# Differential attention in a stage of its own, and the second out-projection begun inside the scan

### Which function is being tuned?

```python
def diff_attention(q, k, v, lam, slopes):
    ...
    def block(start):
        qb = lax.dynamic_slice_in_dim(q, start, Q_BLOCK, axis=3)
        s = jnp.einsum('bhcqd,bhckd->bhcqk', qb, k).astype(jnp.float32) * scale
        ...
        s = s - slopes[None, :, None, None, None] * dist
        s = jnp.where(dist >= 0, s, -jnp.inf)
        p = jax.nn.softmax(s, axis=-1)
        p = p[:, :, 0] - lam * p[:, :, 1]
        return jnp.einsum('bhqk,bhkd->bhqd', p.astype(v.dtype), v)
    ...
def ssd_mixer(...):
    ...
    y = y.reshape(b, l, D_SSM)
    return rmsnorm(y * jax.nn.silu(z.astype(jnp.float32)), norm_w)
    ...
def second_block(...):
    ...
    y_ssm = ssd_mixer(z, xbc, dt_raw, ...)
    y_attn = window_attention_2(q, k, v, attn_sink[i])
    mix = jnp.concatenate([y_ssm.astype(x.dtype), y_attn.astype(x.dtype)], axis=-1) @ w_out[i]
    x = x + rmsnorm(mix, norm_mix_post[i])
    h = rmsnorm(x, norm_mlp_pre[i])
    f = jnp.square(jax.nn.relu(h @ w_up[i])) @ w_down[i]
    x = x + rmsnorm(f, norm_mlp_post[i])
```

### What does the change do?

Differential attention leaves the shared `attention_stage` for a `diff_stage` of its own. The first maps stand in a ring of four tiles and the second maps in a ring of three; scores go three units ahead and biases and exponentials two; all chunks are copied by ScalarE; the units alternate between long query tiles (4 to 7) and short ones (3 to 0). In the second block, `mix_mlp_stage` now calls the scan and hands it the loads of three z tiles, the gain and seven weight tiles, and the high parts of these weights with one square root behind them on ScalarE; z has five buffers in place of two; the regions of the weights and of the transposed y change places in SBUF. The orders of the out-projection's first half change too, and the transposes of the next tile stand inside the product of this one.

```diff
@@ -1554,6 +1339,177 @@
...
+def diff_stage(nc, sem, mem, C, qT, k_hi, k_lo, dv, o_diff, psum2, psum, x_kb, pt_kb, stat_kb, old):
...
+    H = DIFF_HEADS
+    units = []
+    for a, b in ((4, 3), (5, 2), (6, 1), (7, 0)):
+        for h in range(H):
+            units += [(a, h), (b, h)]
+    NU = len(units)
+    AR, BR = 4, 3
+    xa = [mem.at("dxa", kb, [P, SEQ], F32) for kb in x_kb[0:AR]]
+    xb = [mem.at("dxb", kb, [P, SEQ], F32) for kb in x_kb[AR:AR + BR]]
+    pt = [mem.at("dpt", pt_kb + 2 * i, [P, 4, P], F32) for i in range(4)]
+    st = mem.at("dst", stat_kb, [P, 4, 16], F32)
+    s_ready, m_ready, e_ready, p_ready = sem("di_s"), sem("di_m"), sem("di_e"), sem("di_p")
+    t_ready, copied, o_ready, o_done, chain = sem("di_t"), sem("di_copied"), sem("di_o"), sem("di_od"), sem("di_chain")
...
+    def place_x(s):
+        u, i = divmod(s, 2)
+        return xb[u % BR] if i else xa[u % AR]
...
+            def scores(u):
+                t, h = units[u]
+                for s in (2 * u, 2 * u + 1):
+                    m = 2 * h + s % 2
+                    if freed[s] >= 0:
+                        pe.wait_ge(m_ready, freed[s] + 1)
+                    for c in range(0, keys(u), 512):
+                        n = min(512, keys(u) - c)
+                        nc.tensor.matmul(score_bank(s, c, n), qT[:, m, tile(t)], k_hi[:, m, c:c + n], start=True, stop=False)
+                        last = nc.tensor.matmul(score_bank(s, c, n), qT[:, m, tile(t)], k_lo[:, m, c:c + n], start=False,
+                                                stop=True)
+                    last.then_inc(s_ready, 1)
+            def transposes(u):
+                pe.wait_ge(p_ready, u + 1)
+                for c in of_unit[u]:
+                    _, k, n = chunks[c]
+                    if c >= 2:
+                        pe.wait_ge(copied, c - 1)
+                    for i in range(n):
+                        last = nc.tensor.transpose(psum[4 + c % 2][:, tile(i)], xa[u % AR][:, tile(k + i)], C["ident"][:])
+                    last.then_inc(t_ready, 1)
...
+            for u in range(3):
+                scores(u)
+            for u in range(NU):
+                if u + 3 < NU:
+                    scores(u + 3)
+                transposes(u)
+                if u >= 1:
+                    values(u - 1)
+            values(NU - 1)
...
+            def exp(u):
+                for s in (2 * u, 2 * u + 1):
+                    act.wait_ge(m_ready, s + 1)
+                    nc.scalar.activation(place_x(s)[:, 0:keys(u)], place_x(s)[:, 0:keys(u)], ACT.Exp,
+                                         bias=st[:, 0, s % 16:s % 16 + 1], scale=-1.0,
+                                         accum_out=st[:, 1, s % 16:s % 16 + 1]).then_inc(e_ready, 1)
+
+            def copies(u):
+                for c in of_unit[u]:
+                    _, k, n = chunks[c]
+                    act.wait_ge(t_ready, c + 1)
+                    if c >= 4:
+                        act.wait_ge(o_ready, chunks[c - 4][0] + 1)
+                    nc.scalar.activation(pt[c % 4][:, 0:n, :], psum[4 + c % 2][:, 0:n * P].rearrange("p (k q) -> p k q", k=n),
+                                         ACT.Copy).then_inc(copied, 1)
+
+            exp(0)
+            exp(1)
+            for u in range(NU):
+                if u >= 1:
+                    copies(u - 1)
+                if u + 2 < NU:
+                    exp(u + 2)
+            copies(NU - 1)
+
+        @block.vector
+        def _(dve):
+            ch = Chain(dve, chain)
+
+            def bias_min(u):
+                t, h = units[u]
+                n = keys(u)
+                for s in (2 * u, 2 * u + 1):
+                    dve.wait_ge(s_ready, s + 1)
+                    if s % 2 == 0 and u >= AR:
+                        dve.wait_ge(t_ready, of_unit[u - AR][-1] + 1)
+                    if s % 2 and u >= BR:
+                        dve.wait_ge(p_ready, u - BR + 1)
+                    nc.vector.tensor_tensor_reduce(out=place_x(s)[:, 0:n], in0=score_bank(s, 0, n),
+                                                   in1=C["dist"][:, SEQ - n:], scale=-4.0 ** -(h + 1), scalar=3e38,
+                                                   op0=ALU.add, op1=ALU.min, accum_out=st[:, 0, s % 16:s % 16 + 1])\
+                        .then_inc(m_ready, 1)
+
+            def weights(u):
+                a, n = 2 * u % 16, keys(u)
+                dve.wait_ge(e_ready, 2 * u + 2)
+                ch.link(nc.vector.reciprocal(st[:, 2, a:a + 2], st[:, 1, a:a + 2]))
+                ch.link(nc.vector.scalar_tensor_tensor(out=st[:, 3, a:a + 1], in0=st[:, 1, a:a + 1], scalar=C["nlam"][:],
+                                                       in1=st[:, 2, a + 1:a + 2], op0=ALU.mult, op1=ALU.mult))
+                nc.vector.scalar_tensor_tensor(out=xa[u % AR][:, 0:n], in0=xb[u % BR][:, 0:n], scalar=st[:, 3, a:a + 1],
+                                               in1=xa[u % AR][:, 0:n], op0=ALU.mult, op1=ALU.add).then_inc(p_ready, 1)
+
+            def output(u):
+                t, h = units[u]
+                a = 2 * u % 16
+                dve.wait_ge(o_ready, u + 1)
+                nc.vector.tensor_scalar(o_diff[:, t, h * P:(h + 1) * P], psum[6 + u % 2][:, 0:P], st[:, 2, a:a + 1], None,
+                                        ALU.mult).then_inc(o_done, 1)
+
+            bias_min(0)
+            bias_min(1)
+            for u in range(NU):
+                if u + 2 < NU:
+                    bias_min(u + 2)
+                weights(u)
+                if u >= 2:
+                    output(u - 2)
+            output(NU - 2)
+            output(NU - 1)
...
@@ -1595,22 +1551,8 @@
...
+    diff_stage(nc, sem, mem, C, dqT, dkT[0], dkT[1], dv, o_diff, psum2, psum, (41, 45, 49, 53, 16, 20, 82), 73, 81, old)
...
@@ -2653,6 +2595,11 @@
...
+        @block.sync
+        def _(sp):
+            sp.wait_ge(t_done, 3 * len(LATE))
+            first_loads(sp)
...
@@ -2918,22 +2865,25 @@
...
+            first_highs(act)
+
+
+def mix_mlp_stage(nc, sem, mem, a, C, y, scr_z, part_dram, x1_dram, x2_dram, out, big, stored, scan):
 
 
 
     psum = [big[:, 512 * i:512 * (i + 1)] for i in range(8)]
-    A_KB, R_KB, M_KB = 32, 96, 160
+    A_KB, R_KB, M_KB = 96, 32, 160
     T = [mem.at("mhT", A_KB + 32 * i, [P, KT, SEQ], F32R) for i in range(2)]
     fT = [[mem.at("fT", R_KB + 32 * (1 - h) + 16 * i, [P, 4, SEQ], F32R) for i in range(2)] for h in range(2)]
     wo, wu, wd = a["w_out_2"][0], a["w_up_2"][0], a["w_down_2"][0]
     G = DFF // 1024
     RING = 4
     w = Weights(nc, sem, mem, "mm")
-    for c in range(2):
-        w.job(NT, [(wo[k * P:(k + 1) * P, half_cols(c)], R_KB + 32 * c + 4 * k, None) for k in range(KT)])
+    gated = sem("q_gated")
+    w.job(NT, [(wo[k * P:(k + 1) * P, half_cols(0)], R_KB + 4 * ((k + 1) % KT), None) for k in range(KT)])
+    w.job(NT, [(wo[k * P:(k + 1) * P, half_cols(1)], R_KB + 32 + 4 * ((k + 3) % KT), (gated, k - 4) if k >= 5 else None)
+               for k in range(KT)])
     UP, DOWN = {}, {}
     in_ring = []
 
@@ -2962,7 +2912,7 @@
...
-    zt = [mem.at("qz", M_KB + 4 * i, [P, DM], F32) for i in range(2)]
+    zt = [mem.at("qz", kb, [P, DM], F32) for kb in (R_KB + 32, R_KB + 36, R_KB + 40, M_KB, M_KB + 4)]
...
@@ -2993,6 +2943,24 @@
...
+    def z_place(t):
+
+        return (t, 1) if t < 3 else (3 + (t - 3) % 2, (t - 3) // 2 + 1)
+
+    def load_z(sp, t):
+        if t >= 5:
+            sp.wait_ge(gated, t - 1)
+        b, _ = z_place(t)
+        sp.dma_start(zt[b][:], scr_z[tile(t), :]).then_inc(z_in[b], 16)
+
+    def first_loads(sp):
+        load_z(sp, 0)
+        sp.dma_start(g_ssm[:], a["ssm_norm_2"][0].partition_broadcast(P)).then_inc(g_in, 16)
+        for n in range(KT - 1):
+            w.load(sp, n)
+        load_z(sp, 1)
+        load_z(sp, 2)
+
     def part_needed(i):
         c, t = divmod(i, NT)
         return part_dram[tile(t), half_cols(c)]
@@ -3008,14 +2976,16 @@
...
+    def first_highs(act):
+        for n in range(KT - 1):
+            w.high(act, n)
+        nc.scalar.activation(mem.at("qwarm", M_KB + 25.25, [P, 1], F32)[:], C["eps"][:], ACT.Sqrt)
+
+    scan(first_loads, first_highs)
+
     with nc.Block() as block:
...
@@ -3026,17 +2996,15 @@
...
 
-            load_z(0)
-            sp.dma_start(g_ssm[:], a["ssm_norm_2"][0].partition_broadcast(P)).then_inc(g_in, 16)
-            load_z(1)
-            for n in w.steps(0):
-                w.load(sp, n)
+            w.load(sp, KT - 1)
+            load_z(sp, 3)
             sp.dma_start(g_mix[:], a["norm_mix_post_2"][0].partition_broadcast(P)).then_inc(gm_in, 16)
             sp.dma_start(g_mlp[:], a["norm_mlp_pre_2"][0].partition_broadcast(P)).then_inc(gx_in, 16)
             for i in range(4):
                 load_part(i)
             for t in range(2, NT):
-                load_z(t)
+                if t >= 4:
+                    load_z(sp, t)
                 w.load(sp, KT + t - 2)
             for i in range(4, NT):
```

(182 more changed lines are left out.)

### What did one profiled run look like?

How to read it: one execution, slowest core, us unless ns; L and a number is a source line. 1 busy time by engine, 2 the same in 40 slices (tenths; PEclk the granted TensorE clock), 3 DMA queues, 4 the chain that set the end, 5 groups by cost and what they waited for, 6 DMA issues and landing times. The chain is left out here.

```text
span 2719.6 us, 34490 instructions
## 1 busy us (share of the span) xinstructions
PE 2520.6 (93%) x12812; PEld 2097.8 (77%) x12812; DVE 1396.1 (51%) x3016; ACT 1033.5 (38%) x2381; POOL 199.4 (7%) x205
## 2 busy tenths in 40 slices
PE   8999988999978799989989998896999999999998
PEld 6888777989867688866678887664878888888887
DVE  5244247757788742168827531687563133232235
ACT  4222216656765332168722332444342122131222
POOL 2000001000000112012100001440000000000000
PEclk9999989989999899999999999897999999999999
DMA  4111220000000440100021231003431111111123
GB/s 149 34 46 54 90 64 1 1 1 2 1 1 1 163 138 32 36 10 22 26 72 48 96 124 70 1 1 131 138 111 39 55 50 47 47 50 47 47 65 136
DMA packets 105078, 153.04 MB, mean 56 GB/s; under 512 B 35408, under 2 KB 49872, under 8 KB 104912
## 3 DMA queue, kind: packets, MB, share of 16 engines
q1 hardware_dynamic: 96464, 125.67, 14.9%
q0 software_dynamic: 3840, 12.59, 1.2%
q10 hardware_dynamic: 4608, 12.58, 1.2%
HBM read 121.44 MB, written 29.36 MB: 55 GB/s over the span
## 5 line engine op out<-in xcount | busy, mean ns | idle before, releaser
L202 PE MATMUL banks<-mhT,mmwhi 128*128 128x512 f32 x1024 | 316.0, 390 | 3.8 <-ACT qsq L3147 2.8
L193 PE MATMUL banks<-mmwhi,fT 128*128 128x512 f32 x1024 | 315.7, 390 | 3.7 <-ACT qsq L3147 3.7
L193 PE MATMUL banks<-g1whi,hT 128*128 128x512 f32 (+1 forms) x1024 | 303.8, 380 | 8.3 <-ACT gates L428 2.9
L177 DVE TENSOR_TENSOR mmwlo<-mmwraw,mmwhi 128x512 fp32r<-128x512 f32 x144 | 97.2, 690 | 368.8 <-ACT mmwhi L172 368.8
L172 ACT ACTIVATE mmwhi<-mmwraw 128x512 fp32r<-128x512 f32 x144 | 89.3, 629 | 412.1 <-DMA mmwraw<-in_w_down 207.8
L193 PEld LDWEIGHTS banks<-mmwhi,fT 128*128 128x128 f32 x1024 | 191.8, 188 | 45.2 <-ACT qsq L3147 5.4
L202 PEld LDWEIGHTS banks<-mhT,mmwhi 128*128 128x128 f32 x1024 | 191.6, 188 | 45.3 <-ACT qsq L3147 4.1
L193 PEld LDWEIGHTS banks<-g1whi,hT 128*128 128x128 f32 x1024 | 188.4, 189 | 45.7 <-issue 4.2
L202 PE MATMUL banks<-mhT,mmwlo 128*128 128x512 f32 x512 | 199.3, 389 | 0.0
L193 PE MATMUL banks<-mmwlo,fT 128*128 128x512 f32 x512 | 199.3, 389 | 0.0
L193 PE MATMUL banks<-g1wlo,hT 128*128 128x512 f32 (+1 forms) x512 | 193.9, 379 | 0.0
(11 more groups left out here) (430 smaller groups left out, 5125.6 us busy)
## 6 DMA issues: line engine op xcount, KB each, us to landing
mmwraw<-in_w_up SPq DMA_DIRECT2D x64, 256.0 KB, 2.7
mmwraw<-in_w_down SPq DMA_DIRECT2D x64, 256.0 KB, 2.6
g1wraw<-in_w_in SPq DMA_DIRECT2D x56, 256.0 KB, 2.6
g3wraw<-in_w_in SPq DMA_DIRECT2D x40, 256.0 KB, 2.6
qx<-x_scratch SPq DMA_DIRECT2D x16, 512.0 KB, 6.6
xt<-in_x SPq DMA_DIRECT2D x8, 512.0 KB, 5.2
z_scratch<-zst POOLq DMA_DIRECT2D x16, 256.0 KB, 4.0
cw<-in_cmp_w SPq DMA_DIRECT2D x2, 2048.0 KB, 9.7
```

The source lines that it names most:

```text
L177: self.nc.vector.tensor_tensor(self.lo[n][:, c], self.raw[n][:, c], f32(self.hi[n][:, c]), ALU.subtract)\
L193: ins = self.nc.tensor.matmul(out, l, r[:, c], start=k == 0 and i == 0, stop=k == self.nk[j] - 1 and i == 2)
L202: ins = self.nc.tensor.matmul(out, l[:, col], r, start=k == 0 and i == 0, stop=k == self.nk[j] - 1 and i == 2)
```

### How fast was the old version?

| what | us |
|---|---|
| median of 3 runs (lowest to highest) | 2722.64 (2716.48 to 2725.02) |
| the profiled execution: its own time, its span in the trace | 2721.21, 2719.6 |
| busy in the span: TensorE (PE), VectorE (DVE), ScalarE (ACT) | 2520.6, 1396.1, 1033.5 |
| differential attention, 760 to 895 us: PE, DVE, ACT busy | 102.97, 110.06, 70.80 of 135 |
| end of the scan, 1800 to 1878 us: PE, DVE, ACT busy | 68.61, 66.00, 33.21 of 78 |
| start of the out-projection, 1878 to 1898 us: PE, DVE, ACT busy | 1.97, 12.31, 11.27 of 20 |
| its first half, 1898 to 1945 us: PE, DVE, ACT busy | 46.67, 31.51, 18.37 of 47 |

### Faster or slower?

New time over old: 0.9849, so faster.

The kernel after takes 2679.99 us (median of 4 runs, 2676.33 to 2682.47), the kernel before 2719.93 us beside it: a ratio of 0.9849, 95% interval 0.9829 to 0.9869.

What follows compares the result with a forecast made beforehand. VectorE was taken to set the pace in differential attention, and a chain of dependent steps to remain at the seam. 2722.6 less 14 (differential attention) less 11.5 (seam) gave 2697 us, expected between 2686 and 2709 us.

Steps and rivals of the forecast that it cites:

- VectorE sets the pace of this stage: Differential attention: VectorE's 64 bias passes and 32 map differences, about 74 us, are work no other engine can take over.
- two things leave it: Differential attention: VectorE loses its weight copies, some 12 us, and its wait for the second exponential, 15 us.
- The copies: Differential attention: 24 of 48 chunks of transposed weights, about 0.5 us each, go from VectorE to ScalarE; some 12 us.
- The wait for the exponential: Differential attention: VectorE's wait for a unit's second exponential ends; about half a us in each of 32 units, 15 us.
- the discount: Differential attention: part returns as fill, score-bank waits and semaphore latency; 14 us counted as saved, by half of the sum.
- The two terms: Differential attention: copies moved off VectorE, some 12 us, and its ended wait for the second exponential, 15 us.
- The case on the slower side: Differential attention: TensorE stalls on score banks, half a us more per unit, copies gain nothing; about 2732 us; slower at 0.03.
- The seam: Scan's last addition to out-projection: early z tiles and weights shorten the gap; about 11.5 us saved.
- The chain from the scan's last addition to the first product: At the out-projection: gate, square and root, row, transposes, high and low parts remain; about 9 us instead of 24.
- ScalarE's table load: Scan's end: the table load and ScalarE's seven high parts end about 1 us behind the scan.
- The second tile's transposes inside the first product: Out-projection: the second tile's transposes now interrupt the first product, costing 1 to 2 us.
- the forecast's own terms: Seam: chain about 9 us instead of 24, ScalarE about 1 us behind, transposes 1 to 2 us; about 11.5 us left.

### Why was the prediction wrong?

The main cause of the result is the run-ahead in differential attention. The stage fell from 124.25 to 98.60 us, 25.65 us of the 38.8 us that the change's two parts give in the traces; the other 13.15 us are the seam between the scan and the out-projection. With the run-ahead of scores, biases and exponentials alone undone the stage took 130.35 us and the whole kernel, which kept the new seam, 2714.39 us, against 2679.99 us after and 2718.66 us for the kernel before in the same comparison. Moving the copies to ScalarE is worth 8.25 us of the stage, and only with the run-ahead.

- That VectorE sets the pace of this stage, and that two things leave it: right, in the sizes too. The copies were put at 12 us; VectorE was busy for 11.2 us less (100.28 to 89.05 us). The wait for the exponential was put at 15 us; the list of waits before has 15.7 us, that of after none, and VectorE's whole idle time fell by 14.4 us.
- The step that failed is the discount: "Part comes back as fill, as waits for TensorE with its score banks, and as semaphore latency; I count 14 us saved, by half of this sum." Of a sum of 27 us, 25.65 came. What came back is small and can be read: VectorE's waits for scores grew by 3.9 us (0.8 to 4.7 us). Against that, its wait for the transposes ahead of its copies (1.8 us) went with the copies, and its waits for outputs fell by 0.9 us (3.3 to 2.4 us). No row had shown the 13 us that the prediction took off.
- The two terms were added as if each stood for itself. They do not: with nothing ahead, moving the copies changed the stage from 129.75 to 130.35 us, and with the run-ahead from 106.85 to 98.60 us. The sum held only because both were changed, and the prediction did not say so. The Trainium skill (Perfetto Trace Analysis, Optimizing Scalar/DVE Operations) states that where VectorE is saturated, offloading work to ScalarE may make sense. The runs agree for the stage in which VectorE no longer waits for the exponential (8.25 us) and show no gain for the stage in which it does.
- The case on the slower side, TensorE's queue stalled on score banks, by half a us in each unit: this wait exists, but it is 4.7 us in nine places and not 16 us. It comes from the alternation of long and short units: with the units in the order of before, query tile by query tile, it was 0.8 us and the stage 2.25 us shorter.
- The seam: right in its direction and near in its size, though not in each step. The chain from the scan's last addition to the first product was put at about 9 us for 24 us, with 1 us more for ScalarE's table load; it is 8.7 us for 23.75 us with that 1.0 us inside, so the chain itself is 7.7 us. The second tile's transposes inside the first product were to cost 1 to 2 us. From its first matmul to the first addition it takes 9.4 us (1853.19 to 1862.6) for 7.5 us (1900.30 to 1907.8), but the transposes are only 0.87 us of the difference; the rest, 1 us, goes with TensorE's clock, which is at its lower level for 5.8 us at the start of this stretch (0.50 from 1853.19 to 1859 us), against 3.7 us before (0.50 from 1900.30 to 1904 us). All together 13.15 us came, where 11.5 us were forecast; the forecast's own terms (24 less 9, less 1, less 1 to 2) give 12 to 13 us.
- The prediction had nothing on the scan, which was 5.95 us shorter in the profiled execution. Its time goes with the granted clock from run to run (182.80 us at 0.98, and 188.50 us at 0.93 in a kernel with the same scan and seam), so no run shows these 5.95 us as an effect of the change; a smaller effect is not excluded, as only two traces have the old scan (188.75 and 186.40 us). Without it the two parts give 25.65 + 13.15 = 38.8 us, and the medians moved by 39.9 us.

What stays open: the new stage with the old seam gave 22.9 us and the new seam with the old stage 10.0 us by their medians, together 7 us less than both at once. The stretches that the change touches add up in the traces, and 25.65 and 13.35 us lie within the intervals of these two medians (13.9 to 31.5 us, and 7.6 to 16.3 us); no run here divides it further.

### What carries over to other kernels?

Ask of work that shall leave an engine whether it stands in that engine's busy time or in a wait that it would have anyway: here the same 24 copies were worth nothing while VectorE stood waiting for ScalarE, and 8.25 us once the biases ran two units ahead. When the gross saving of a stage is read from its busy and idle times, take off only what a row shows: the halving, which no row supported, left this prediction 11.65 us short in that stage, of the 14.4 us by which it missed. A reordering that comes along with a good change can still cost: the alternation of long and short units, a part of this change, made the stage 2.25 us longer in the traces.

### What did the runs show of the hardware?

The scan is the same program for TensorE in all these kernels (885 or 886 matmuls recorded), and it took 182.80 us at a mean granted clock of 0.98, 183.50 us at 0.97, 184.90 and 185.50 us at 0.96, 186.40 us at 0.94 and 188.5 to 188.75 us at 0.93, in an order that does not follow the changes. At one place of the trace before, the clock fell to 1.2 GHz over a pause of 2.82 us, which ended 0.1 us after VectorE's operand was done (a row of eight small matmuls took 1.94 us, against 1.08 us after a pause of 1.00 us). Six microseconds of a stage in which nobody touched TensorE's program are thus as much as a small change brings, and show only where stretches are compared with their clock beside them.
